# Meta tokens' keys and values as float32 products in four column strips

**Profiler page.** One profiled execution on the slowest core, in us unless ns is written; L12 is line 12 of the kernel. 1 busy time (PEld: TensorE's weight loads), 2 busy tenths in 40 slices (PEclk: granted clock), 3 DMA queues, 4 the chain that ended last, 5 costly groups with the idle time before them and its releaser, 6 DMA issues.

```text
span 1697.3 us, 26697 instructions
## 1 busy us (share of the span) xinstructions
PE 1661.5 (98%) x10629; PEld 1567.0 (92%) x10629; DVE 572.4 (34%) x906; ACT 505.6 (30%) x1209; POOL 360.6 (21%) x342
## 2 busy tenths in 40 slices
PE   8999999999999999999999999999999998699999
PEld 7999999999999999999998999898989897599977
DVE  5323233333200000023435353444344443555211
ACT  6111222111211111123434343534343443522200
POOL 3212211212121211233121211212121310422400
PEclk8999999999999999999999999999999999899999
DMA  5111111111121221343233333424242222543433
GB/s 166 38 38 49 37 49 37 37 37 49 43 88 66 80 77 65 90 132 86 66 105 89 98 97 86 109 70 114 73 118 61 77 68 74 160 148 121 152 100 99
DMA packets 208116, 142.16 MB, mean 84 GB/s; under 512 B 8342, under 2 KB 194278, under 8 KB 208028
## 3 DMA queue, kind: packets, MB, share of 16 engines
q1 hardware_dynamic: 208028, 140.94, 28.1%
HBM read 112.98 MB, written 27.93 MB: 83 GB/s over the span
## 4 chain that ended last, share of the span: by engine, by line
PE 94%; ACT 2%; DMA 1%; DVE 1%; issue 1%; POOL 0%; SPq 0%; ACTq 0%; DVEq 0%; POOLq 0%
PE bank_p L70 17%; PE bank_p L71 17%; PE bank_p L72 17%; PE bank_o L1117 5%; PE bank_z L1065 4%; PE bank_z L71 3%; PE bank_z L70 3%; PE bank_z L72 3%; PE bank_s L70 3%; PE bank_s L71 3%; PE bank_s L72 3%; PE bank_o L71 3%; PE bank_o L70 2%; PE bank_o L72 2%; PE bank_t L1106 2%; PE bank_t L1078 2%
## 5 line engine op out<-in xcount | busy, mean ns | idle before, releaser
L70 PE MATMUL bank_p<-x_hi,w_hi 128*128 128x384 f32 (+1 forms) x768 | 262.9, 342 | 0.7 <-ACT c_part L499 0.7
L72 PE MATMUL bank_p<-x_hi,w_lo 128*128 128x384 f32 (+1 forms) x768 | 261.1, 340 | 0.0
L71 PE MATMUL bank_p<-x_lo,w_hi 128*128 128x384 f32 (+1 forms) x768 | 260.8, 340 | 0.0
L153 POOL TENSOR_TENSOR w_lo<-w_raw,w_hi 128x1024 fp32r<-128x1024 f32 x56 | 139.6, 2492 | 550.6 <-ACT w_hi L148 550.6
L70 PE MATMUL bank_p<-wqkv_hi,x_hi 128*128 128x384 f32 (+1 forms) x640 | 218.1, 341 | 0.0
L72 PE MATMUL bank_p<-wqkv_hi,x_lo 128*128 128x384 f32 (+1 forms) x640 | 211.6, 331 | 0.0
L71 PE MATMUL bank_p<-wqkv_lo,x_hi 128*128 128x384 f32 (+1 forms) x640 | 211.4, 330 | 0.0
L70 PEld LDWEIGHTS bank_p<-x_hi,w_hi 128*128 128x128 f32 x768 | 144.8, 189 | 2.7 <-DVE conv_out L634 1.6
L72 PEld LDWEIGHTS bank_p<-x_hi,w_lo 128*128 128x128 f32 x768 | 144.6, 188 | 0.0
L71 PEld LDWEIGHTS bank_p<-x_lo,w_hi 128*128 128x128 f32 x768 | 144.6, 188 | 0.0
L1396 DVE TENSOR_TENSOR_SCAN one_minus_beta<-one_minus_beta 128x1040 f32<-128x1040 f32 (+8 forms) x72 | 118.0, 1639 | 46.0 <-ACT one_minus_beta L1234 46.0
(11 more groups left out here) (281 smaller groups left out, 3335.4 us busy)
## 6 DMA issues: line engine op xcount, KB each, us to landing
w_raw<-in_w_in SPq DMA_DIRECT2D x48, 512.0 KB, 3.8
cache_k_rows<-in_cache_k SPq DMA_DIRECT2D x64, 256.0 KB, 3.7
cache_v_rows<-in_cache_v SPq DMA_DIRECT2D x64, 256.0 KB, 4.6
wqkv_raw<-in_w_in SPq DMA_DIRECT2D x24, 512.0 KB, 5.3
m_part_scratch<-gates_out SPq DMA_DIRECT2D x8, 576.0 KB, 2.8
gate_scratch<-gates_out SPq DMA_DIRECT2D x8, 576.0 KB, 2.8
gate_s<-gate_scratch SPq DMA_DIRECT2D x8, 576.0 KB, 3.8
m_part<-m_part_scratch SPq DMA_DIRECT2D x8, 576.0 KB, 4.8
```

Source lines behind the costliest of these rows:

```text
L70: pe.matmul(out, lh(k), rh(k), start=k == 0, stop=False)
L71: pe.matmul(out, lh(k), rl(k), start=False, stop=False)
L72: mm = pe.matmul(out, ll(k), rh(k), start=False, stop=k == KC - 1)
L153: pool.tensor_tensor(self.lo[:, s, :, :], self.raw[:, s, :, :], self.hi[:, s, :, :].bitcast(F32), ALU.subtract).then_inc(self.lo_ok, 1)
```

**Old kernel.**

| what | value |
|---|---|
| time, median of 3 runs | 1700.82 us (1700.53 to 1701.08) |
| span of the profiled execution | 1697.3 us |
| TensorE busy | 1661.5 us (98%) |
| VectorE busy | 572.4 us (34%) |
| ScalarE busy | 505.6 us (30%) |
| GpSimd busy | 360.6 us (21%) |
| TensorE's share of the chain that ended last | 94% |
| mean granted TensorE clock | 0.991 |

**Reference program.**

```python
hp = jnp.concatenate([meta, x_prompt], axis=1)          # 16 + 1024 rows
xn = rmsnorm(x, norm_g)
p = jnp.einsum('btd,de->bte', xn, w_in) + b_in          # d = 1024
b_c, c_c, h_c, z_c, q, k, v, z_s, g_c, g_s = jnp.split(p, SPLIT_OFFSETS, axis=-1)
q = rmsnorm(q.reshape(bsz, t, SB_HEADS, SB_HEAD_DIM), q_norm_g)
k = rmsnorm(k.reshape(bsz, t, SB_HEADS, SB_HEAD_DIM), k_norm_g)
...
y_s = silu(z_s) * sum_s A[t,s] v_s                      # stick-breaking weights A
```

**Modification.** The meta rows of x are kept once more in float32 (`xm`, copied by ScalarE while x is turned). The 24 split products of the meta tile at the end of each head are gone; in their place eight float32 products with the unsplit weight run in four strips of the array, 32 columns apart, just behind the first cached scores of the head before, into unused columns of `bank_o`. Each strip holds the sum over two eighths of the depth. VectorE adds the four strips and the bias one after another for the keys, then for the values, in the place where it added the bias before. The sample tile's rows are now turned right behind the last slot of the head. The load of the weight for the head after next also waits for the strips.

```diff
@@ front, tensor / scalar
+                if p == 2:
+                    pe.wait_ge(meta_raw, j + 1)
...
+                if p == 0:
+                    act.activation(c.xm[:, 4 * j:4 * j + 4, :],
+                                   x_banks[0][j][:, :].rearrange("p (k n) -> p k n", k=4)[:, :, 0:n],
+                                   ACT.Copy).then_inc(meta_raw, 1)
@@ attention
-FIRST_P, NPROJ = TILES + 1, TILES + 3
+FIRST_P, NPROJ = TILES, TILES + 2
...
+    meta_parts = [c.bank_o[32 * q:32 * q + META, P:3 * P] for q in range(4)]
@@ sync
                     sp.wait_ge(w3_lo, 4 * h + 8)
+                    sp.wait_ge(meta_ok, h + 2)
                     load_qkv(sp, h + 2)
@@ tensor
+        def meta_strips(h):
+
+            pe.wait_ge(w3_in, 48 * (h + 1))
+            if h:
+                pe.wait_ge(meta_out, h)
+            for k in range(KC):
+                mm = pe.matmul(meta_parts[k % 4], c.xm[:, k, :], w3[:, k, P:3 * P], start=k < 4, stop=k >= 4)
+            mm.then_inc(meta_ok, 1)
...
             cache_scores(h, plan, 0)
             cache_scores(h, plan, 1)
             if nxt:
+                meta_strips(h + 1)
                 silu_gate(h, 2, z_bank(h, par, 2))
...
             if nxt:
-                project(h + 1, TILES - 1, proj_bank(h, par, 2 + TILES - 1))
                 turn_rows(h + 1, TILES - 2, turn_bank(h, plan, ("x", TILES - 2)))
-                silu_gate(h + 1, 0, proj_bank(h, par, 2 + TILES),
+                silu_gate(h + 1, 0, proj_bank(h, par, 1 + TILES),
                           lambda: turn_rows(h + 1, TILES - 1, turn_bank(h, plan, ("x", TILES - 1))))
...
-        for t in range(TILES):
+        for t in range(TILES - 1):
             project(0, t, (t, c.bank_p[t % 2]), (lambda: turn_first(t - 2)) if t >= 2 else None)
-        turn_first(TILES - 2)
-        silu_gate(0, 0, (TILES, c.bank_p[TILES % 2]), lambda: turn_first(TILES - 1))
-        front_stored.gate_banks_read(pe)
+            if t == 0:
+                front_stored.gate_banks_read(pe)
+                front_stored.meta_in(pe)
+                meta_strips(0)
+        turn_first(TILES - 3)
+        silu_gate(0, 0, (TILES - 1, c.bank_p[(TILES - 1) % 2]), lambda: turn_first(TILES - 2))
+        turn_first(TILES - 1)
@@ vector
+        def meta_rows(h, q, before):
+
+            t, s = META_TILE, META_TILE % 2
+            dve.wait_ge(meta_ok, h + 1)
+            dve.wait_ge(t_full, before + 1)
+            dve.wait_ge(k_stored[s], 16 * (TILES // 2) * h + 16 * (t // 2) + 16)
+            for n, (dst, e, x, sem) in enumerate([(qkn[0:META, s, P:2 * P], 0, P, rows_ok),
+                                                  (v[0:META, q, t, :], P, 2 * P, meta_out)]):
+                for part in range(4):
+                    if part:
+                        dve.wait_ge(meta_sum, 6 * h + 3 * n + part)
+                    mm = dve.tensor_tensor(dst, meta_parts[part][:, e:e + P],
+                                           dst if part else bias3[0:META, x:x + P], ALU.add)
+                    mm.then_inc(meta_sum if part < 3 else sem, 1)
...
             if nxt:
-                rows(h + 1, 1 - par, pairs + par, TILES - 1, proj_bank(h, par, 2 + TILES - 1))
+                meta_rows(h + 1, 1 - par, turn_bank(h, plan, ("x", META_TILE - 2))[0])
                 normalise(h + 1, TILES - 1)
-                z_silu(h + 1, 0, proj_bank(h, par, 2 + TILES))
+                z_silu(h + 1, 0, proj_bank(h, par, 1 + TILES))
```

More of the change, by code:

```diff
@@ L222, in front @@
     hi_ok, lo_ok = c.sem("x_hi"), c.sem("x_lo")
+    meta_raw = c.sem("x_meta_raw")
     small_turned, small_out = c.sem("small_turned"), c.sem("small_out")
@@ L666, in gate_banks_read, with meta_in @@
         eng.wait_ge(s_ok, 3 * KC + 3)
+    def meta_in(eng):
+        eng.wait_ge(meta_raw, 2)
     def all_stored(eng):
@@ L673, in front @@
     done = Group()
-    done.y_c_used, done.stored = y_c_used, all_stored
+    done.y_c_used, done.stored, done.meta_in = y_c_used, all_stored, meta_in
     done.conv_banks_read, done.gate_banks_read = conv_banks_read, gate_banks_read
@@ L806, in attention @@
     y_last_ok = c.sem("last_y_s_lo_ok")
+    meta_ok, meta_out, meta_sum = c.sem("meta_strips_ok"), c.sem("meta_strips_out"), c.sem("meta_sum")
+    meta_parts = [c.bank_o[32 * q:32 * q + META, P:3 * P] for q in range(4)]
     def rows_of(t):
@@ L816, in proj_bank @@
     def proj_bank(h, par, n):
-        return FIRST_P + NPROJ * h + n, c.bank_p[(FIRST_P + par + n) % 2]
+        return FIRST_P + NPROJ * h + n, c.bank_p[(FIRST_P + NPROJ * h + n) % 2]
     def z_bank(h, par, n):
@@ L823, in z_bank @@
             return proj_bank(h, par, n - 1)
-        return FIRST_P + NPROJ * h - 1, c.bank_p[(FIRST_P + par - 1) % 2]
+        return FIRST_P + NPROJ * h - 1, c.bank_p[(FIRST_P + NPROJ * h - 1) % 2]
     def head_block(name, h):
@@ L947, in sync @@
             store(0, 0, t)
-            if t < 3:
-                load_qkv(sp, 1, [t])
+            if t == 1:
+                sp.wait_ge(meta_ok, 1)
+            if 1 <= t < 4:
+                load_qkv(sp, 1, [t - 1])
             if t == FIRST_Z_AFTER + 2:
@@ L1012, in tensor @@
     def tensor(pe):
+        def meta_strips(h):
[5 more added lines that the diff above has]
+            mm.then_inc(meta_ok, 1)
         def project(h, t, number, between=None):
-            n, (c0, c1) = rows_of(t), tile_cols(t)
-            a = P if t == META_TILE else 0
+            c0, c1 = tile_cols(t)
             num, bank = number
@@ L1023, in project @@
                     pe.wait_ge(w3_lo, 4 * h + j + 1)
-                mm = split_product(pe, bank[0:n, a:3 * P], (lambda k: c.xh[:, k, c0:c1], lambda k: c.xl[:, k, c0:c1]),
-                                   (lambda k: w3h[:, k, a:3 * P], lambda k: w3l[:, k, a:3 * P]), (2 * j, 2 * j + 1))
+                mm = split_product(pe, bank[:, 0:3 * P], (lambda k: c.xh[:, k, c0:c1], lambda k: c.xl[:, k, c0:c1]),
+                                   (lambda k: w3h[:, k, :], lambda k: w3l[:, k, :]), (2 * j, 2 * j + 1))
             mm.then_inc(proj_ok, 1)
@@ L1346, in head @@
                 act.wait_ge(y_ok, h + 1)
-                z_sigmoid(h + 1, 0, proj_bank(h, par, 2 + TILES))
+                z_sigmoid(h + 1, 0, proj_bank(h, par, 1 + TILES))
             else:
@@ L1362, in scalar @@
         copy_rows(0, TILES - 1, (TILES - 1, c.bank_t[(TILES - 1) % 2]))
-        z_sigmoid(0, 0, (TILES, c.bank_p[TILES % 2]))
+        z_sigmoid(0, 0, (TILES - 1, c.bank_p[(TILES - 1) % 2]))
         all_heads(act, head)
@@ L1367, in rows @@
         def rows(h, q, pairs, t, number):
-            n, s = rows_of(t), t % 2
-            a = P if t == META_TILE else 0
+            s = t % 2
             num, bank = number
@@ L1376, in rows @@
             dve.wait_ge(k_stored[s], 16 * (TILES // 2) * h + 16 * (t // 2) + 16)
-            dve.tensor_tensor(qkn[0:n, s, a:2 * P], bank[0:n, a:2 * P], bias3[0:n, a:2 * P],
-                              ALU.add).then_inc(rows_ok, 1)
-            dve.tensor_tensor(v[0:n, q, t, :], bank[0:n, 2 * P:3 * P], bias3[0:n, 2 * P:3 * P],
+            dve.tensor_tensor(qkn[:, s, :], bank[:, 0:2 * P], bias3[:, 0:2 * P], ALU.add).then_inc(rows_ok, 1)
+            dve.tensor_tensor(v[:, q, t, :], bank[:, 2 * P:3 * P], bias3[:, 2 * P:3 * P],
                               ALU.add).then_inc(proj_out, 1)
+        def meta_rows(h, q, before):
[11 more added lines that the diff above has]
+                    mm.then_inc(meta_sum if part < 3 else sem, 1)
         def normalise(h, t):
@@ L1452, in vector @@
         dve.wait_ge(gain_in, 32)
-        for t in range(TILES):
+        for t in range(TILES - 1):
             rows(0, 0, 0, t, (t, c.bank_p[t % 2]))
             normalise(0, t)
-        z_silu(0, 0, (TILES, c.bank_p[TILES % 2]))
+        meta_rows(0, 0, META_TILE - 2)
+        normalise(0, TILES - 1)
+        z_silu(0, 0, (TILES - 1, c.bank_p[(TILES - 1) % 2]))
         all_heads(dve, head)
@@ L1743, in build @@
         c.xl = c.sb(ctx, "x_lo", [P, KC, TOK], F32R)
+        c.xm = c.sb(ctx, "x_meta", [P, KC, META])
         first, front_done = front(c, d)
```

**Outcome.** Change in run time: +0.98%.

The changed kernel takes 1717.34 us (median of 4 runs, 1713.76 to 1719.43) against 1700.67 us before (1699.06 to 1701.08). The ratio is 1.0098, with a 95% interval of 1.0085 to 1.011: slower by about 16.7 us. The profiled execution took 1716.34 us; its span is 1714.5 us, 17.2 us above the span of before.

A forecast was written before the change was run, and what follows sets the result against it. TensorE was taken to bound the attention stage, with the sample tile's chain setting the head borders. Strips 3.5 + VectorE's adds 6 - first head 1 = +8.5 us, plus 3.5 us for the clock: 1713 us, range 1705 to 1727 us.

The forecast's parts named there:

- The removal buys nothing at the borders: At the seven head borders, removing 2.7 us of meta products gains nothing; TensorE waits for the sample tile's chain anyway.
- The clock: At some borders, new idle lowers TensorE's clock and slows the gate product, 1 to 2.5 us a time: +3.5 us.
- VectorE's longer chain: At the meta keys' transpose, four dependent adds make TensorE wait 0.8 to 0.9 us, seven times: +6 us.
- The strips: Inside the heads, eight products of 256 columns take an estimated 0.5 us, seven times: +3.5 us.
- The first head: In the first head, whose next product is ready to run, part of the removed 2.7 us is kept: 1 us less.

**Why the prediction was right, and where its sum was not.**

The forecast was slower, 1713 us with a range of 1705 to 1727 us; the change measured 1717.34 us against 1700.67 us. The main cause is the clock. The change takes 24 products away from a place where TensorE was only filling a wait, it then idles 2.86 us at each of seven borders of heads, the granted clock falls to 0.50 (1.2 GHz) within the idle or just behind it, and the gate product that follows runs at half pace: the stretch from the turn of the sample rows to that of the meta rows grew from 3.50 us to 4.79 to 6.26 us, 12.9 us in the seven borders together. The second cause is the strips, 0.88 us in each of seven heads. That the middle of the range was within 5 us of the result is in part luck: the sum had 6 us for VectorE's adds that cost next to nothing here, and about 9 us too little for the clock.

- **The removal buys nothing at the borders: right.** The step said that the sample tile's chain, and not the meta products, sets when its rows are turned. With the products cut to one and nothing else changed, TensorE waited 2.74 us at every border, and the kernel was slower by about 6.9 us (ratio 1.0038). At the one border where the clock happened to stay up, the stretch took 3.50 us, as before.
- **The clock: right mechanism, mis-sized.** The sum had 3.5 us for it, and it came to 12.9 us, since the fall came at every one of the seven borders and cost 1.3 to 2.8 us a time. The Trainium skill, page "TensorE: Matmul & The Clock Gate", section "HAM oscillation — how this bites in real kernels", describes bursts of products between waits that each start at the lower clock. The trace agrees at the border whose gate product started at 0.50 (1337 to 1341 us), and in part at the border where the product started at 1.00 and the clock fell within it (0.71 between 967 and 968 us). Putting the old products back, with their results thrown away, kept the clock at 1.00 and brought the stretch to 4.32 us at every border within 0.01 us; the kernel with more work took 1712.12 us, 4 to 5 us less, though the intervals of the two ratios to the kernel before overlap (1.0055 to 1.0095 and 1.0085 to 1.011).
- **VectorE's longer chain: the step that failed.** The sum had 6 us for the meta keys that come 0.8 to 0.9 us later. At the borders of the changed kernel they cost nothing: with two adds in place of eight it took 1716.59 us, 0.75 us less. The gate product at half pace covers them, and the meta rows were ready 0.6 us before TensorE asked at the second border. The delay itself was priced well: with the clock kept up TensorE waited about 0.75 us for VectorE at each border, and two adds in place of eight then saved 5 us (1707.0 us). So keeping the clock up gives back only a part of the 12.9 us at the borders, because VectorE's chain is the next limit: the stretch of 4.32 us is still 0.82 us above the 3.50 us of before. The prediction added two delays that run side by side; the longer of the two counts.
- **The strips: mis-sized.** 0.5 us a head was forecast, and a head grew by 0.88 us once the products were put back and VectorE's adds cut to two. The estimate took 32 records of the trace for 32 products; each product of unsplit float32 values leaves two records, so they were 16.
- **The first head: about right.** The sum kept 1 us of the removal there. Its stage, from the first projection to the first turn of cached keys, went from 47.28 us (740.87 to 788.15) to 46.88 us (739.34 to 786.22), 0.4 us less with one run of strips in it. TensorE waited there once for the meta rows, 1.47 us, and 0.52 us with two adds in place of eight.

The sum by measured terms: 12.9 us at the borders and 7 x 0.88 = 6.2 us of strips, less the 1.9 us by which the profiled execution of the changed kernel was ahead at 786.22 us, give 17.2 us, the difference of the spans. Of those 1.9 us, 1.5 us lie ahead of the first projection and aren't the change's: the granted clock between 20 and 25 us read 0.50 in the profile of before and 1.00 in that of after, and of the four kernels tried besides two read 0.50 and two 1.00 there. The first projection began at 740.6 to 741.0 us in the three profiles with 0.50 and at 738.7 to 739.3 us in the three with 1.00.

What stays open is the spread of the changed kernel, 1713.8 to 1719.4 us. The mean granted clock was 0.988 in its fastest run, 0.985 in the next and 0.983 in the two slowest, so how often and how long the clock falls is the likely cause; only one of these runs left a trace, so it isn't shown border by border. Why the clock stayed up at one border with the same idle isn't shown either.

**What to carry to other kernels.**

Work that fills a wait is free, and taking it away can be worse than free: ask first what releases the next instruction, and if that isn't the work removed, look first whether the new, shorter work can stand in the gap rather than ahead of it; no run here tried that with the strips. When a TensorE stage is left with an idle of some microseconds, read the granted clock of the stretch behind it, since the busy share can read 100% at either clock. Two delays that lie side by side count once, so price them as the longer of the two, and find out the second by removing the first.

**What the runs showed of the hardware.**

With an idle of 2.86 us at each border of the changed kernel the clock fell from 2.4 to 1.2 GHz at all seven. With 2.74 us, where the products were cut to one, it fell at six and stayed up at the seventh; in the four us ahead of the sample rows' turn TensorE had been busy for 1.26 us at that border (1143.02 to 1147.02 us) and for the same 1.26 us at borders with a fall (959.30 to 963.30 us). With the old products put back into the idle it fell at none. The Trainium skill, page "TensorE: Matmul & The Clock Gate", section "Part 1: The HAM clock gate (the "warmup" mystery)", has two states in its table, at effective clocks of 1.2 and 2.4 GHz; the finer slices of the border agree, at 1.00 and 0.50 with mixed values only in the slices where the clock changes (0.71 and 0.58).

Eight float32 products of 16 rows by 256 columns in four strips held TensorE for 0.98 us, against about 2.7 us for the 24 split products that they stand for. By these times the strips are the cheaper form where products are the limit, VectorE's added sums aside; at these borders the products only filled a wait, so nothing was saved.
